# Four staging buffers and a second engine for the rotation in a dilated attention stage

## What was changed

In the attention stage:

- `stK` and `stV` have four buffers each instead of two, laid over `attnT`, which is written only by the last steps of the stage.
- The difference and the sum of the rotation (L705, L706) are issued by GpSimd; VectorE keeps the two products. GpSimd issues the loads of `xa` and the weights between them.
- TensorE's scores and products wait for the tiles that they read, no longer for all rotations and values of their chunk.
- The second half of a unit's mask is multiplied behind the rotation of the step that follows.
- The first weight block and the first block of `xa` are loaded in two halves each, and the first chunk takes its four v steps ahead of its q steps.

Outside it: the sample state `Sin` has two buffers instead of one, each loaded ahead; the last three transposed tiles of the output stage are copied by VectorE in the up stage, no longer by ScalarE; in the down stage VectorE splits its two layer norms so that the work of another tile lies between statistics and normalisation, and ScalarE copies the transposed tile (`columns_of`) one turn earlier; some waits share a semaphore.

```diff
-                self.steps = [("k", 0), ("k", 1), ("k", 2), ("k", 3), ("v", 0), ("v", 1), ("q", 0), ("v", 2), ("q", 1), ("v", 3)]
+                self.steps = [("k", 0), ("k", 1), ("k", 2), ("k", 3), ("v", 0), ("v", 1), ("v", 2), ("v", 3), ("q", 0), ("q", 1)]
...
-            stK = T(st, "stK", (128, 2, 2, 256)); stV = T(st, "stV", (128, 2, 512))
+            stK = attnT[:].rearrange("p a t -> p (a t)")[:, 0:4096].bitcast(F32).rearrange("p (i a t) -> p i a t", i=4, a=2)
+            stV = attnT[:].rearrange("p a t -> p (a t)")[:, 4096:8192].bitcast(F32).rearrange("p (i n) -> p i n", i=4)
...
-            Sin = orow[0].bitcast(F32).rearrange("p (h v) -> p h v", h=4)
+            Sin = [orow[n][:, 0:2048].bitcast(F32).rearrange("p (h v) -> p h v", h=4) for n in (0, 4)]
...
-            weight(2, 0)
-            block(CHUNKS[0])
+            cols = lambda ap, h: ap.rearrange("p (k t) -> p k t", k=8)[:, :, h * 256:(h + 1) * 256]
+            for h in range(2):
+                q.dma_start(out=W[:, wset[2], 0, :, h * 256:(h + 1) * 256], in_=cols(wdil_d[2, 0], h)).then_inc(*w0_in[h].tick(0, 16))
+                q.dma_start(out=xa[:, 0, :, h * 256:(h + 1) * 256], in_=cols(xa_d[2][0], h)).then_inc(*xa0_in[h].tick(0, 16))
...
+            def turned(key, n, outs):
+
+                t = rtmp[:, turn[0] % 2, :, 0:n]
+                turn[0] += 1
+                pool.wait_ge(DONE, key)
+                q.tensor_tensor(outs[0], t[:, 0], t[:, 3], op=ALU.subtract)
+                q.tensor_tensor(outs[1], t[:, 1], t[:, 2], op=ALU.add).then_inc(*rope_ok.tick(key))
+
+            def stage_free(key):
+                n = KST[key]
+                if n >= 4:
+                    old = [k for k in KST if KST[k] == n - 4][0]
+                    pool.wait_ge(kout[n % 4], old); pool.wait_ge(kcast_ok, old)
+                return n % 4
+
...
+                    if what == "k":
+                        lo, hi = ck.blocks[x // 2]
+                        if out_k(ck, s):
+                            i = stage_free(key)
+                            turned(key, hi - lo, [stK[:, i, a, 0:hi - lo] for a in range(2)])
+                        else:
+                            turned(key, hi - lo, [Kb[:, b, 2 * (x % 2) + a, lo:hi] for a in range(2)])
...
+                    if s == 0 and 1 <= ck.n < 15:
+                        block(CHUNKS[ck.n + 1])
...
-                    pe.wait_ge(rope_ok, ("st", ck.n, max(i for i in range(len(ck.steps)) if ck.steps[i][0] != "v")))
-                    pe.wait_ge(DONE, ("st", ck.n, max(i for i in range(len(ck.steps)) if ck.steps[i][0] == "v")))
-                    if ck.n in KLAST:
-                        pe.wait_ge(kcast_ok, KLAST[ck.n])
+                    for key in ck.k_steps((prev, own)):
+                        pe.wait_ge(kcast_ok if key in KST else rope_ok, key)
+                    for key in ck.q_steps(u):
+                        pe.wait_ge(rope_ok, key)
...
-                    if ck.n in VLAST:
-                        pe.wait_ge(vcast_ok, VLAST[ck.n])
+                    for t in (prev, own):
+                        key = ck.where("v", t)
+                        pe.wait_ge(vcast_ok if key in VST else DONE, key)
                     pe.wait_ge(pm_ok, ("S", ck.n, s, 1))
...
-                dve.wait_ge(DONE, key)
-                v.tensor_tensor(outs[0], t[:, 0], t[:, 3], op=ALU.subtract)
-                v.tensor_tensor(outs[1], t[:, 1], t[:, 2], op=ALU.add).then_inc(*rope_ok.tick(key))
...
+            def masked(ck, s, n, m, i):
+                dve.wait_ge(DONE, ("S", ck.n, s, i))
+                p = P[:, n % 2, i * 1024:(i + 1) * 1024].rearrange("p (x k) -> p x k", x=4)
+                v.tensor_tensor(p, p, m, op=ALU.mult).then_inc(*pm_ok.tick(("S", ck.n, s, i)))
...
+                    if behind:
+                        masked(*behind, 1)
+                        behind = None
...
-                    for i in range(2):
-                        dve.wait_ge(DONE, ("S", ck.n, s, i))
-                        p = P[:, n % 2, i * 1024:(i + 1) * 1024].rearrange("p (x k) -> p x k", x=4)
-                        v.tensor_tensor(p, p, m, op=ALU.mult).then_inc(*pm_ok.tick(("S", ck.n, s, i)))
+                    masked(ck, s, n, m, 0)
+                    behind = (ck, s, n, m)
...
+            for b in range(2):
+                q.dma_start(out=Sin[b].rearrange("p h v -> p (h v)"), in_=st_d[b]).then_inc(*sin_in[b].tick(b, 16))
             for b in range(16):
-                if b:
-                    sp.wait_ge(gss_out, b - 1)
-                q.dma_start(out=Sin.rearrange("p h v -> p (h v)"), in_=st_d[b]).then_inc(*sin_in.tick(b, 16))
                 sp.wait_ge(DONE, ("skv", b, 1))
-                q.dma_start(out=gss_o[b], in_=Sin.rearrange("p h v -> p (h v)")).then_inc(*gss_out.tick(b, 16))
+                q.dma_start(out=gss_o[b], in_=Sin[b % 2].rearrange("p h v -> p (h v)")).then_inc(*gss_out[b % 2].tick(b, 16))
+                if b + 2 < 16:
+                    sp.wait_ge(gss_out[b % 2], b)
+                    q.dma_start(out=Sin[b % 2].rearrange("p h v -> p (h v)"), in_=st_d[b + 2]).then_inc(*sin_in[b % 2].tick(b + 2, 16))
...
+                if m < 3:
+                    i = NO - 3 + m
+                    key = ("x1T", i)
+                    dve.wait_ge(FULL, key)
+                    v.tensor_copy(x1_cols(i), PS[key].bitcast(BF16).rearrange("p (k t) -> p k t", k=8)).then_inc(*PS.done(key))
...
+            columns_of(0)
+            half_width(1)
             for t in range(2, NDT + 2):
                 i = t - 2
-                columns_of(i)
-                if i + 1 < NDT:
-                    half_width(i + 1)
...
                             act.wait_ge(res_ok, (i - 1, h))
                         a.activation(psg[:, h, :], PS[key], AF.Sigmoid).then_inc(*PS.done(key))
+                    if i + 1 < NDT:
+                        columns_of(i + 1)
+                    if t < NDT:
+                        half_width(t)
                     deviation(act, "y", i, 128, st2[:, 1, :])
...
+            dve.wait_ge(lnp3_in, 3)
+            for i in range(NDT + 3):
                 if i < NDT:
-                    second(i)
-                third(i - 2)
+                    sums(i)
+                if i >= 3:
+                    normal("y", i - 3, sty, lnpv[2])
+                if i < NDT:
+                    normal("x2", i, stx, lnpv[0])
+                if 2 <= i < NDT + 2:
+                    embedded(i - 2)
```

More of the change, by code:

```diff
@@ L151, in k_out, with where, k_steps, q_steps @@
         return self.g == 2 or (blk == 2 and (self.g == 1 or self.segs[0][0] == 3))
+    def where(self, kind, x):
+        return "st", self.n, self.steps.index((kind, x))
+    def k_steps(self, tiles):
+        return [self.where("k", 2 * blk + qd) for blk in sorted({t // 2 for t in tiles}) for qd in range(2)]
+    def q_steps(self, u):
+        return [self.where("q", qd if self.g == 2 else 2 * (u // 2) + qd) for qd in range(2)]
     def v_out(self, tile):
@@ L429, in pool_att @@
             block(CHUNKS[1])
[L430 to L441, removed]
+            turn = [0]
@@ new lines, in pool_att @@
+            for kind, ck, s in attention_order():
+                g, b = ck.g, ck.n % 2
+                if kind == "small":
+                    key = ("small", g, s)
+                    if s < 2:
+                        i = stage_free(key)
+                        turned(key, 136, [stK[:, i, a, 0:136] for a in range(2)])
+                    elif s < 4:
+                        turned(key, 136, [QB[g][:, 2 * (s - 2) + a, :] for a in range(2)])
+                elif kind == "step":
+                    key = ("st", ck.n, s)
+                    what, x = ck.steps[s]
+                    if what == "k":
+                        lo, hi = ck.blocks[x // 2]
+                        if out_k(ck, s):
+                            i = stage_free(key)
+                            turned(key, hi - lo, [stK[:, i, a, 0:hi - lo] for a in range(2)])
+                        else:
+                            turned(key, hi - lo, [Kb[:, b, 2 * (x % 2) + a, lo:hi] for a in range(2)])
+                    elif what == "q" and g == 2:
+                        turned(key, 256, [Qb[:, b, 2 * x + a, 0:256] for a in range(2)])
+                    elif what == "q":
+                        lo = (x // 2) * 256
+                        turned(key, 256, [Qb[:, b, 2 * (x % 2) + a, lo:lo + 256] for a in range(2)])
+                    if s == 0 and 1 <= ck.n < 15:
+                        block(CHUNKS[ck.n + 1])
+                        if ck.n + 1 == 3:
+                            weights(1)
+                        if ck.n + 1 == 9:
+                            pool.wait_ge(FULL, last_step(CHUNKS[7]))
+                            weights(0)
+                        if ck.n + 1 == 13:
+                            pool.wait_ge(FULL, last_step(CHUNKS[11]))
```

(53 more changed lines are left out.)

150 lines of the change are left out of this document (82 added, 68 removed).

## What the kernel has to compute

```python
# dilated attention: 3 groups (w128 r1, w512 r4, w2048 r16), 8 heads of 64
q, k = rope(x @ Wq, pos), rope(x @ Wk, pos); v = x @ Wv
# rope: [x1 * cos - x2 * sin, x2 * cos + x1 * sin]
s = where(valid, q . k * scale, -1e30); p = exp(s - max)
yb = combine over groups(p @ v / sum(p)) @ w_br_dil    # new k, v rows are outputs too
# gated linear attention: o_t = q_t . S; S = exp(g) * S + k^T v; the sample state S is read and written
x = layer_norm(ALPHA * x + (sig(ga) * ya + sig(gb) * yb) @ w_out)
f = (gelu(conv(x @ w_a)) * (x @ w_u)) @ w_down
x = layer_norm(ALPHA * x + f)
x = layer_norm(ALPHA * x + sigmoid(x @ w_ple_gate) * (pe @ w_ple_proj))
```

## Where the time went without the edit

| | us |
|---|---|
| median of three runs | 2265.93 (2263.15 to 2269.44) |
| the profiled execution's own time | 2263.93 |
| span of its slowest core (core 7) | 2262.9 |
| PE busy | 2010.0 (89%) |
| DVE busy | 1338.0 (59%) |
| ACT busy | 945.4 (42%) |
| POOL busy | 222.5 (10%) |

### Its profile

One profiled execution on the slowest core, in us unless ns is written; L12 is line 12 of the kernel. 1 busy time (PEld: TensorE's weight loads), 2 busy tenths in 40 slices (PEclk: granted clock), 3 DMA queues, 4 the chain that ended last, 5 costly groups with the idle time before them and its releaser, 6 DMA issues.

```text
span 2262.9 us, 45780 instructions; the slowest of 8 cores (2244.2 to 2262.9 us)
## 1 busy us (share of the span) xinstructions
PE 2010.0 (89%) x16675; PEld 1103.1 (49%) x16675; DVE 1338.0 (59%) x2492; ACT 945.4 (42%) x1770; POOL 222.5 (10%) x239
## 2 busy tenths in 40 slices
PE   3788888888688888899999899999789999999994
PEld 2555566555434444445666444444344444444441
DVE  2566678667545455555776443336766666567875
ACT  1334233223243444444766432224665555434343
POOL 1000000000100000000000000002400000023332
PEclk9989899899799999999999899999999999999997
DMA  8655723421496886776666251203645211332221
GB/s 148 122 119 102 156 57 79 92 58 24 83 149 136 157 166 144 138 159 144 122 123 123 82 89 34 37 14 119 178 91 97 49 33 34 68 94 76 80 70 49
DMA packets 70333, 220.27 MB, mean 97 GB/s; under 512 B 8674, under 2 KB 32098, under 8 KB 60900
## 3 DMA queue, kind: packets, MB, share of 16 engines
q0 software_dynamic: 34304, 137.75, 36.0%
q1 hardware_dynamic: 35812, 79.61, 10.5%
HBM read 315.36 MB, written 39.70 MB: 157 GB/s over the span
## 4 chain that ended last, share of the span: by engine, by line
PE 58%; DVE 14%; DMA 10%; issue 10%; ACT 6%; POOL 1%; DVEq 1%; ACTq 0%; SPq 0%; POOLq 0%
PE ps L1830 13%; PE ps L940 12%; PE ps L1543 9%; PE ps L514 4%; PE ps L507 4%; PE ps L1531 3%; DMA gss<-sb_onT 3%; DMA sb_onT<-st 2%; DVE sb_rtmp L702 2%; ACT sb_P L652 2%; DMA scr_x<-sb_xr 2%; DVE sb_rtmp L703 2%; PE ps L525 1%; DMA kvk<-sb_stK 1%; PE ps L536 1%
## 5 line engine op out<-in xcount | busy, mean ns | idle before, releaser
L1830 PE MATMUL ps<-sb_xT,sb_r 128*128 128x512 bf16 x1280 | 279.5, 379 | 0.0
L507 PE MATMUL ps<-sb_xa,sb_aw 128*128 128x256 bf16 (+1 forms) x2048 | 229.1, 270 | 34.6 <-DMA sb_xa<-xa 23.3
L940 PE MATMUL ps<-sb_r,sb_xT 128*128 128x512 bf16 x1008 | 237.8, 388 | 4.2 <-DVE sb_khat L1381 4.2
L507 PEld LDWEIGHTS ps<-sb_xa,sb_aw 128*128 128x128 bf16 x2048 | 188.7, 99 | 71.7 <-issue 42.8
L1830 PEld LDWEIGHTS ps<-sb_xT,sb_r 128*128 128x128 bf16 x1280 | 124.4, 98 | 146.3
L514 PE MATMUL ps<-sb_aw,sb_xa 128*128 128x512 bf16 x576 | 138.1, 383 | 26.5 <-DVE sb_rtmp L703 26.4
L940 PEld LDWEIGHTS ps<-sb_r,sb_xT 128*128 128x128 bf16 x1008 | 99.3, 100 | 123.4 <-issue 18.3
L702 DVE TENSOR_TENSOR sb_rtmp<-ps,sb_tab 128x512 f32<-128x512 f32 (+1 forms) x128 | 83.5, 653 | 100.1 <-PE ps L507 76.9
L1352 DVE CAST sb_vb<-ps 128x512 bf16<-128x512 f32 x64 | 44.3, 691 | 160.8 <-PE ps L940 160.8
L1912 DVE SCALAR_TENSOR_TENSOR sb_cacc<-sb_attnT,sb_cw,sb_cacc 128x512 f32<-128x512 f32 x88 | 66.1, 752 | 107.9 <-ACT sb_cacc L1881 107.8
L1543 PE MATMUL ps<-sb_xT,sb_wm 128*128 128x512 bf16 x512 | 120.9, 379 | 0.0
(11 more groups left out here) (302 smaller groups left out, 3704.7 us busy)
## 6 DMA issues: line engine op xcount, KB each, us to landing
sb_xT<-xg POOLq DMA_DIRECT2D x16, 1024.0 KB, 15.2
sb_kvKA<-ka POOLq DMA_DIRECT2D x16, 1024.0 KB, 10.4
sb_kvVA<-va POOLq DMA_DIRECT2D x16, 1024.0 KB, 15.8
sb_xa<-xa POOLq DMA_DIRECT2D x8, 1280.0 KB, 12.3
sb_kvKB<-kb POOLq DMA_DIRECT2D x16, 640.0 KB, 19.3
sb_kvVB<-vb POOLq DMA_DIRECT2D x16, 640.0 KB, 21.7
sb_r<-wu POOLq DMA_DIRECT2D x20, 512.0 KB, 5.2
sb_aw<-wdil POOLq DMA_DIRECT2D x9, 1024.0 KB, 26.0
```

The costliest lines, as they stand in the source:

```text
L507: ins = t_.matmul(ps[:, a * 256:a * 256 + n], w[0][:, k, (2 * qd + a) * 128:(2 * qd + a + 1) * 128], src(k), start=k == 0, stop=k == 7)
L940: ins = t_.matmul(ps[:, 0:512], x_of(i, k), w(k), start=k == 0, stop=k == 7)
L1830: ins = t_.matmul(ps[:, 0:n], w[:, f % 2, k, col:col + 128], xcols(k, c)[:, 0:n], start=k == 0, stop=k == 7)
```

## Expected

The prediction took TensorE to bound the kernel, busy for 2010 of 2263 us, with only gaps to win. Its terms, 8 + 20 + 18 + 20 + 20 + 15 = 101 us, led to 2165 us, range 2130 to 2210 us (8 in 10).

## Timing with the edit

Faster: a run takes 3.9% less time than it did.

The changed kernel takes 2178.61 us (median of four runs, 2172.28 to 2181.32). Its ratio to the kernel before is 0.961, with a 95% interval of 0.9577 to 0.9642, so it is faster by 3.6% to 4.2%. The time lies 13.6 us above the forecast 2165 us and inside the range. Some executions on eight cores run disturbed, with a lower clock on half of the cores; the times and ratios of the experiments leave them out.

The account below looks back on a forecast made before the run.

Parts of the forecast that it names:

- TensorE's gaps as the prize: Whole kernel: TensorE is busy for 2010 of 2263 us, so only its gaps can be won; the changed places hold most.
- The store of staged keys: Attention stage: one store holds the chain for 21.46 us; four buffers let VectorE and TensorE run through it, 20 us.
- The scores' waits for a value that they don't read: Attention stage: scores wait 24.7 us for the last value's cast, which they don't read; 18 us won.
- The rotation moved to GpSimd: Attention groups 1 and 0: four operations leave VectorE, which no longer sets the pace; with some mask delays, 20 us.
- GpSimd at 0.6 us an operation: Attention stage: 112 full rotations of 1.2 us take GpSimd 134 us in 600, and it keeps up.
- The halved first loads: Kernel start: the first matmul waits 23.3 us for whole blocks; halves take off 8 us.
- The sample state's second buffer: Outside attention: five waits of 24.9 us in all stand behind the state's reload; a second buffer hides 20 us.
- The down stage: Down stage: the 20.2 us wait for the transposed tile goes when its copy is issued ahead of the sigmoids, 15 us.
- The strongest way to a slower kernel: GpSimd and VectorE slow each other in SBUF, or rotations delay loads: 168 us lost, 2333 us; chance of slower 0.05.

## Afterwards

### Why the prediction was right, and which steps missed

**The main cause.** The kernel got faster by 87 us because TensorE has fewer and shorter gaps. The attention stage gave 61.9 us (617.5 to 555.6 us): 51 us less time without a matmul, and 11 us less matmul time at a mean granted clock of 0.96 for 0.93. The largest single cause there is that VectorE multiplies the second half of a unit's mask behind the next rotation. With that order alone put back the stage took 584.1 us, 28.5 us more, and the kernel 2201.7 us. It works on the PSUM bank: the two products of the rotation free the bank that TensorE's next projection takes, and in the old order they stood behind ScalarE's second exponential and the second mask. The period of a unit (the scores and products of 128 queries, with the projections put between them) went from 7.5 to 6.8 us or so. It is not a cause by itself, though. In the kernel before, the same order alone shortened the units to 6.8 us and left the stage at 618.5 us, since TensorE's products then waited 23.2 us for the late mask (14.3 us before, core 1), the scores still 26.6 us for the last staged value, and the matmuls took 8 us longer at a mean granted clock of 0.91 for 0.935 (cores 0 to 5). The single undos add up to 70.9 us (28.5 mask, 17.9 buffers, 17.0 waits, 7.5 rotation), more than the 61.9 us gained, so the parts overlap. The change also lets TensorE take a unit's products one short step later between the groups, which gives the late mask its time there; which companion the mask's order needs most wasn't tried.

**TensorE's gaps as the prize: right.** Between the two profiled executions the span fell by 91.7 us, TensorE's busy time by 13.4 us of that, and the rest, 78 us, is gaps. The matmuls are the same in number; the 13.4 us, in which the granted clock rose, are in no term of the forecast. That the forecast lies within 14 us of the result is in part luck: it took 66 us from the attention stage, which gave 61.9, with a wrong reason for 20 of them, and the sample state's surplus stands against the down stage's miss.

**The store of staged keys, forecast at 20 us: right.** With two staging buffers instead of four the stage took 573.5 us, 17.9 us more. With GpSimd on the rotation, the wait reaches TensorE by another way than the forecast's: GpSimd waits for the store, and ScalarE's copies behind it.

**The scores' waits for a value that they don't read, forecast at 18 us: right.** With the waits for whole chunks put back, of the products too, the stage took 572.6 us, 17.0 us more, and TensorE waited 26.5 us at the scores (core 0).

**The rotation moved to GpSimd, forecast at 20 us: the reason wrong.** The forecast read the unit as bound by VectorE's work, 6.58 of 7.5 us, and gave its cure to the four operations moved away, and to the mask's order only a share. With the whole rotation back on VectorE and the mask behind, the units kept 6.8 to 7.3 us with VectorE busy for 90% of them; with the rotation on GpSimd and the mask in front, they were back at 7.5 us. The move is worth 5 to 8 us of the stage (4.7 us with the mask in front, 7.5 with it behind), lost in the passages between groups, and the kernel's times with and without it overlap; the mask's order is worth 28.5 us. A unit of 7.5 us with an engine busy for 6.58 of it looked like an engine at its limit and was a chain of waits through it.

**GpSimd at 0.6 us an operation: mis-sized.** A quarter of the 2355 ns of a four times longer addition is 0.59 us, and the trace shows 0.73 us, and 1.04 us where the mask is multiplied beside it. It kept up all the same: 223 us busy in the 559 us of the stage.

**The halved first loads, forecast at 8 us: too much.** The first matmul starts at 18.4 us for 23.3 us (medians of the cores), 4.9 us earlier. Why halves give only a fifth of the wait back wasn't tried.

**The sample state's second buffer, forecast at 20 us: right in kind.** With one buffer the stage took 641.8 us for 626.2 us, so it is worth 15.6 us. The stage gained 26.6 us; the other 11 us were not traced to a part of the change, though with one buffer the same wait is already 4 to 15 us shorter than before.

**The down stage, forecast at 15 us: missed.** The wait for the transposed tile (20.2 us) went as forecast, and a tile's period, 15.2 us for most of the stage before, was 14.3 us for eight of the tiles. But the stage gained only 2.0 us. Two placements took the gain back: VectorE waits 26.0 us ahead of its first tile for parameters of a later norm, and GpSimd asks for the embeddings only after a finished tile, for which TensorE waits 17.4 us. With both moved the stage took 276.0 us for 293.2 us (295.2 us in the kernel before), and the kernel 2160.4 us. The forecast took its 15 us from the wait that vanished and didn't look for the waits that the new order adds.

**The strongest way to a slower kernel, GpSimd and VectorE slowing each other or GpSimd's loads coming late: both exist and are small here.** In the attention stage VectorE's rotation products kept their 0.68 us, and the stage with the rotation on VectorE is no shorter. One load of `xa` that GpSimd issues between rotations comes late: TensorE waits 1.2 to 2.8 us for it at about 130 us on six of the eight cores. In the down stage one of VectorE's multiplications takes 2.84 us in the mean for 1.23 before, 17 times, where it meets GpSimd's addition; what that costs TensorE wasn't tried.

### What to carry to other kernels

- When an in-order engine frees a buffer that the bound engine needs, put the operation that frees it ahead of everything that waits for a third engine, and check that the consumer of what was put off can wait that long: the reorder shortened the units inside a chunk by 0.7 us here, and the stage only where the consumers had room to wait.
- An engine busy for 88% of a unit isn't shown to be its limit: with the other order the units were shorter with it busy for 90%. Look at what stands ahead of the operation that the bound engine waits for; the load counts only when nothing there is a wait.
- A wait that is lifted out of a loop to its front is paid at the first turn: look for when its data is first used.

### What the runs showed of the hardware

VectorE and GpSimd held each other up wherever VectorE's operation read two tensors in SBUF beside a rotation or an addition on GpSimd. In the changed down stage the multiplication by the norm's scale (two SBUF inputs) begins while GpSimd adds, and lasts until GpSimd is done and its own time is over (core 7, timeline):

```profile
1993.66 2.78 POOL L2025 TENSOR_TENSOR sb_r<-sb_r,sb_lnp 128x1024 f32<-128x1024 f32 x1 [8.17 <-DVE sb_r L2175]
1994.35 3.18 DVE L2175 TENSOR_TENSOR sb_r<-sb_r,sb_smp 128x1024 f32<-128x1024 f32 x1
```

GpSimd ends at 1996.44 us, VectorE 1.09 us later. So it goes 14 times out of 17 on this core: 3.17 to 3.19 us each, ended 1.08 to 1.09 us after GpSimd. The mean of that multiplication rose from 1225 ns before to 2839 ns. In the attention stage it is GpSimd that loses: its first operation of a k rotation takes 1.04 us where the mask, begun 0.23 us earlier, is multiplied beside it, and 0.73 us where it is not or with the mask in front, while VectorE's products, of which one input is in PSUM, leave it alone. The Trainium skill says so under "SBUF: two separate sides" on the page SBUF — State Buffer: the pair of ports that both use is an exclusive lock for a whole instruction, wanted by a VectorE operation with two SBUF inputs, and the loser blocks fully. The trace nearly agrees: 1.09 us after GpSimd's end is 0.13 us less than VectorE's whole 1.22 us alone, and GpSimd's 1.04 us end 0.58 us after the mask's, 0.15 us less than its 0.73 us alone.
